# A decoder step on one core: w_in streamed in 14 pieces and in two passes, sample's pages requested earlier, planner's due times changed

## Chip, cores and metric
The kernel runs on one core of a Trainium2 chip. The metric is the device time of one launch in microseconds (us), median of several runs.

## What is computed (the reference, cut)
A decoder layer for 1024 prompt tokens and 32 sample tokens (8 sequences of 4), all in float32, width 1024:

```
h = rms_norm(x) @ w_in                        # 1024 x 3400: qa ka va qi ki wi | qr kr vr gr
rope on qa, ka, qi, ki and on qr, kr
sc = sum_h wi * relu(qi_h . ki);  keep the top 256 keys of each token
att = softmax(qa . ka over the kept keys) @ va
ret = chunkwise retention(qr, kr, vr) with a carried state, group norm, silu(gr)
x1 = x + [att, ret] @ w_out
n = rms_norm(x1);  q = n @ w_q;  top 16 x top 16 sub-keys -> 16 experts per head, 8 heads
y = x1 + sum over 128 experts of gate * gelu(u_e . n) * v_e
out = rms_norm(y)
```

Each token uses 128 experts, and each expert's row (u and v) has 8 KB. The sample tokens have their own caches (2048 keys each, in pages) and retention states.

## The kernel before
**Tiles.** The prompt is 8 tiles of 128 tokens (0 to 7), and the sample tokens are tile 8, called SAMPLE. The kernel first projects all nine tiles, in the order PROJECTED = 1, 2, ... 8, 0. All of w_in (13.9 MB) lies in the SBUF tensor `weights`. For each tile SP loads x (`load_x`), PE transposes it (L831) and multiplies it with w_in in seven groups of up to 512 columns (L858), ACT copies the groups out with a scale, DVE rotates (`rotate`, L1253 to L1258), PE transposes the keys (L840, L841), and SP stores the row block h into DRAM (`h_scratch`). Tile 0 comes last, and its h stays in `Hb`.

**Chains.** After that each tile t goes through a *front* (indexer scores, 32 rounds of `topk` at L1351 and L1352, attention, retention, `mixT`) and a *back* (w_out at L970, norm, `peerq` at L996, `keys` at L1012, `top`, `best`, `pick`). When `pick` has ended, the semaphore `chosen` is raised (L1479). Then come the *units* of the tile: POOL gathers one expert row for each of 128 tokens (1 MB, L1838) into one of 8 slots of `ring`. DVE takes the dot product (L1489), ACT makes gelu, gate and a diagonal matrix (L1748 to L1758), and PE adds the scaled row into `yacc` (`sums`, L1033). PE's `seed` (L1023) begins each tile's accumulation. A prompt tile has 64 units of 2 rows, SAMPLE has 16. `finish` ends a tile. `ring` lies in the same SBUF bytes as the upper half of w_in, so no unit can start before the projection has ended.

**Order.** All engines follow one list, which `make_schedule` writes when the kernel is built. It simulates PE ("P") and DVE ("D") with the costs and lags in the `Step` entries. Among the steps of an engine that are ready within NEAR = 0.4 us of the first, it takes the one with the earliest due time:

```
fronts = [Stream(front_steps(t), (t - 2) * PERIOD - LEAD, PERIOD) for t in range(TILES + 1)]
backs = [Stream(back_steps(t), (t - 1) * PERIOD, 0.9 * PERIOD) for t in range(TILES + 1)]
...
yield "D", at, t * PERIOD + PERIOD * k / units(0), "unit"
```

PERIOD is 400 us, LEAD 150 us. A stream's due times are spread over its length in proportion to cost + 0.3. In the plan the arrival of a unit's two rows takes 5.24 us (ROW = 2.62). A back of tile t needs `seed` of tile t-1. The short results of PE go round four PSUM banks in the order of the list, and each engine's instructions run strictly in that order.

**Sample.** Front 8 turns 8 gathered pages of indexer keys into scores (`sscores`), ranks 2080 scores in 32 rounds, and then turns pages of K (`slogits`) and V (`svalue`), two buffers for each kind. Each page is requested at the step that needs it, after the page two before it has been read.

## Time and profile before
| | |
|---|---|
| median of 3 runs | 3703.0 us (3694.38 to 3703.91) |
| profiled execution | 3710.33 us, of which span 3708.5 us |
| busy in the span | PE 3159.0 us (85%), DVE 2593.8 (70%), ACT 1249.3 (34%), POOL 1245.5 (34%) |
| DMA | 1242.28 MB, 1128.34 MB of them expert rows and pages gathered by POOL |
| HBM rate in most slices after the 7th | 372 to 421 GB/s |

The page divides the span into 40 slices of 92.7 us. An engine's busy time counts its own instructions. For every wait the profile names the engine or transfer that ended it.

### The profile page before, as it was taken

The numbers are of one execution on the slowest core, as the hardware profiler recorded it, in microseconds if no ns is written. First come the engines' busy times: TensorE is split into PE (matmuls) and PEld (weight loads), VectorE is DVE, ScalarE is ACT, GpSimd is POOL, SyncE is SP. The second block draws the span as 40 slices with busy tenths as digits, with TensorE's granted clock in tenths as the row PEclk, the third lists the DMA queues.
The fourth block names the chain that finished last, engine by engine and source line by source line (L and its number), as shares of the span: only waits on it lengthen the run. The fifth ranks groups of instructions, "written<-read, shape, count | busy, mean of one in ns | idle before, by whom it ended". The sixth has DMA issues, their size and how long they took to land.

```text
span 3708.5 us, 31960 instructions
## 1 busy us (share of the span) xinstructions
PE 3159.0 (85%) x9551; PEld 1549.9 (42%) x9551; DVE 2593.8 (70%) x6052; ACT 1249.3 (34%) x3568; POOL 1245.5 (34%) x1084
## 2 busy tenths in 40 slices
PE   9999875988898889888987899789887389897876
PEld 4444453543354335434543454345433234343421
DVE  2222248788968898889889988998746988444645
ACT  1111122353245325432642264236232033332322
POOL 0000002444344434443443344344342034433432
PEclk9999977999999999999999999999898689998999
DMA  5111215999999999999999999999998179999998
GB/s 205 54 50 48 75 65 236 414 421 421 409 402 422 407 411 407 421 412 385 421 418 384 380 390 416 376 372 404 357 407 321 51 289 421 421 381 343 421 421 341
DMA packets 190142, 1242.28 MB, mean 335 GB/s; under 512 B 22672, under 2 KB 27152, under 8 KB 50640
## 3 DMA queue, kind: packets, MB, share of 16 engines
q0 software_dynamic: 155520, 1128.34, 74.7%
q1 hardware_dynamic: 34448, 111.89, 7.9%
q8 instruction: 77, 1.26, 0.1%
q14 instruction: 97, 0.79, 0.1%
HBM read 1218.76 MB, written 20.72 MB: 334 GB/s over the span
## 4 chain that ended last, share of the span: by engine, by line
PE 46%; DVE 25%; DMA 22%; issue 3%; ACT 2%; POOL 1%; SPq 0%; ACTq 0%; DVEq 0%; POOLq 0%
PE yacc L1033 24%; DMA weights<-in_uv,eid 20%; PE bank L858 11%; DVE weights L1489 8%; DVE kv L1352 5%; DVE tiny L1351 4%; PE bank L996 3%; PE bank L946 1%; PE bank L922 1%; DVE weights L1218 1%; PE bank L970 1%; POOL weights L1838 1%; PE bank L937 1%; ACT diag L1758 1%; PE bank L1012 1%
## 5 line engine op out<-in xcount | busy, mean ns | idle before, releaser
L1033 PE MATMUL yacc<-weights,diag 128*128 128x512 f32 (+1 forms) x4224 | 1985.3, 619 | 270.7 <-ACT diag L1758 270.2
L1838 POOL DMA_INDIRECT weights<-in_uv,eid x1056 | 1220.0, 1155 | 2405.2 <-PE yacc L1033 1740.2
L1489 DVE CUSTOM_DVE_ANT_0 weights<-weights,xn 128x1024 f32<-128x1024 f32 x1056 | 1273.8, 1224 | 598.0 <-DMA weights<-in_uv,eid 585.1
L1033 PEld LDWEIGHTS yacc<-weights,diag 128*128 128x128 f32 (+1 forms) x4224 | 795.3, 194 | 1346.9 <-issue 899.3
L1748 ACT ACTIVATE gl<-hv 128x2 f32<-128x2 f32 x528 | 107.2, 203 | 1557.8 <-DVE hv L1489 1557.0
L1758 ACT ACTIVATE diag<-main,coef 128x128 f32<-128x128 f32 x1024 | 357.4, 394 | 67.0 <-PE yacc L1033 50.7
L1751 ACT ACTIVATE coef<-gl,gate 128x1 f32<-128x1 f32 x1056 | 253.4, 287 | 17.3
L1351 DVE MAX8 tiny<-kv 128x8 f32<-128x384 f32 (+6 forms) x224 | 245.0, 1094 | 3.0
L1352 DVE MATCH_REPLACE8 kv<-tiny,kv 128x384 f32<-128x384 f32 (+6 forms) x224 | 241.6, 1079 | 0.0
L858 PE MATMUL bank<-weights 128*128 128x512 f32 (+1 forms) x560 | 232.1, 577 | 3.6 <-DMA weights<-in_w_in 3.6
L858 PE MATMUL bank<-weights,mid 128*128 128x512 f32 (+3 forms) x448 | 183.1, 570 | 0.0
L858 PEld LDWEIGHTS bank<-weights 128*128 128x128 f32 x560 | 107.1, 192 | 126.6 <-issue 120.5
L996 PEld LDWEIGHTS bank<-weights 128*128 128x128 f32 x1152 | 142.2, 202 | 17.7 <-issue 12.0
L996 PE MATMUL bank<-weights 128*128 128x128 f32 (+1 forms) x1152 | 143.0, 286 | 3.5 <-ACT weights L1710 3.5
L1253 DVE TENSOR_TENSOR weights<-Hb,weights 128x80 f32<-128x80 f32 (+2 forms) x15 | 5.8, 389 | 194.1 <-ACT tinya L1638 193.7
L970 PE MATMUL bank<-weights 128*128 128x512 f32 (+1 forms) x288 | 137.1, 614 | 3.1 <-DMA weights<-in_w_out 1.4
L858 PEld LDWEIGHTS bank<-weights,mid 128*128 128x128 f32 (+1 forms) x448 | 75.8, 170 | 105.6 <-issue 102.0
L1422 DVE FIND_INDEX8 weights<-weights 128x8 uint32<-128x128 f32 (+1 forms) x396 | 109.1, 287 | 0.0
L1253 DVE TENSOR_TENSOR weights<-spare,weights 128x80 f32<-128x80 f32 (+5 forms) x12 | 4.6, 386 | 142.2 <-ACT tinya L1638 141.9
L1418 DVE MAX8 weights<-weights 128x8 f32<-128x128 f32 (+1 forms) x396 | 96.1, 284 | 2.0 <-ACT weights L1734 0.8
L984 PE MATMUL bank<-main,xn 128*128 128x128 f32 (+1 forms) x72 | 14.0, 360 | 97.8 <-DVE xn L1405 97.8
L1710 ACT ACTIVATE weights<-bank 128x512 f32<-128x512 f32 (+1 forms) x45 | 24.7, 558 | 204.2 <-PE bank L984 111.4
(244 smaller groups left out, 2407.0 us busy)
## 6 DMA issues: line engine op xcount, KB each, us to landing
weights<-in_w_out SPq DMA_DIRECT2D x72, 512.0 KB, 9.7
weights<-in_uv,eid POOLq DMA_INDIRECT x1056, 11.6
weights<-in_w_in SPq DMA_DIRECT2D x6, 2048.0 KB, 19.4
Hb<-h_scratch SPq DMA_DIRECT2D x7, 1700.0 KB, 10.5
h_scratch<-Hb SPq DMA_DIRECT2D x4, 1700.0 KB, 5.5
h_scratch<-spare SPq DMA_DIRECT2D x3, 1700.0 KB, 5.5
nw<-in_wffn SPq DMA_DIRECT2D x9, 512.0 KB, 9.0
nw<-in_wfin SPq DMA_DIRECT2D x9, 512.0 KB, 15.2
```

Source lines behind the costliest of these rows:

```text
L858: mm = nc.tensor.matmul(b[0:R, 0:w], xT[p % 2][:, k, 0:R], win[:, k, 512 * n:512 * n + w], start=(k == 0), stop=(k == KC - 1))
L970: mm = nc.tensor.matmul(b[0:R, :], mixT[:, k, 0:R], wout_sb[i % 4][:, 512 * (k - k2):512 * (k - k2 + 1)], start=(k == 0), stop=(k == KC - 1))
L996: mm = nc.tensor.matmul(b[:, (h % 4) * R:(h % 4 + 1) * R], wq_sb[:, k, h * P:(h + 1) * P], nT[:, k, 0:R], start=(k == 0), stop=(k == KC - 1))
L1033: mm = nc.tensor.matmul(yacc[0:W, 512 * j:512 * (j + 1)], diag[:, n % 4, 0:W], ring[:, n % RING, D + 512 * j:D + 512 * (j + 1)], start=Fal ...
L1351: link(V.max(tiny[0:R, 40:48], a))
L1352: link(V.match_replace(a, tiny[0:R, 40:48], a, CHOSEN))
L1422: ins = V.max_index(idxs[:, half], vals[:, half], a)
L1489: ins = V.tensor_tensor_reduce(u, u, xn[:, t % 2, :], 1.0, 0.0, ALU.mult, ALU.add, hv[:, n % RING:n % RING + 1])
L1748: A.activation(gl[:, c:c + PAIR], hv[:, c:c + PAIR], ACT.Gelu).then_inc(gelu_ready, 1)
L1751: ins = A.activation(coef[:, c + s:c + s + 1], gl[:, c + s:c + s + 1], ACT.Copy, scale=gates[:, PAIR * k + s:PAIR * k + s + 1])
L1758: A.activation(diag[:, n % 4, 0:W], select[:, 0:W], ACT.Copy, scale=coef[:, n % RING:n % RING + 1]).then_inc(diag_ready, 1)
L1838: pool.indirect_dma_start(dst, None, table, bass.IndirectOffsetOnAxis(ap=ids, axis=0)).then_inc(s, 16)
```

## The change
1. w_in is laid out in DRAM in 14 pieces (13 of 256 columns, one of 72), each contiguous for a partition, and streamed twice through three buffers of 1 MB. In the first pass each piece is multiplied with tiles 0 and 1. In the second pass each is multiplied with tiles 2 to 8. x of all tiles is transposed in the first pass and stays in SBUF. Tile 0's h stays in `Hb`; the pieces of the others go through five small buffers `hc`, are rotated there piece by piece, and are stored (1 KB for a token).
2. The second pass is a stream of the planner, due at 1e5 on PE, so that every ready step of fronts and backs 0 and 1 goes ahead of a piece. Units of any tile, and fronts from 2 on, wait for the end of the second pass.
3. Sample's indexer pages have four buffers (two of them in `Hb`), four are requested at `swi`, and pages of K and V are requested as soon as the buffer is free. Front 8's due times are spread over 1.3 periods. Some lags change: `sscores` 8.0 to 2.0, `swiT` 0.3 to 12.0, the last `slogits` 4.0 to 1.2.

```
+COLS = [(c, 256) for c in range(0, 1280, 256)] + [(1280, 72)] + [(c, 256) for c in range(1352, 3400, 256)]
...
+def project_steps():
+    steps, late = [], None
+    for n in range(PIECES):
+        for t in range(FIRST, TILES + 1):
+            steps.append(Step("piece", t, n, "P", 3.5 if n != 5 else 1.7, 0, 0.7))
+            if late:
+                steps.append(Step("rotate", late[0], late[1], "D", 2.2 if 6 <= late[1] < ROTATED else 1.4 if late[1] < 6 else 0.0, 2, 0.3))
...
-    s = [("project", t, p) for p, t in enumerate(PROJECTED)]
+    s = [("rows", 0, 0), ("rows", 1, 0)]
+    for n in range(PIECES):
+        s.append(("piece", 0, n))
...
+        s.append(("piece", 1, n))
+        s.append(("rotate", 1, n))
...
+        if n + 2 <= TILES:
+            s.append(("rows", n + 2, 0))
...
+    fronts = [Stream(front_steps(t), (t - 2) * PERIOD - LEAD, PERIOD if t < TILES else LAST * PERIOD) for t in range(TILES + 1)]
...
+    project.due = [1e5 if e.on == "P" else -1e6 for e in project.steps]
...
-        if t in chosen:
+        if t in chosen and projected:
...
+            def load_piece(j):
+                n = j % PIECES
+                c0, w = COLS[n]
+                if j >= 3:
+                    filled(sp, ("proj", FIRST - 1 if j - 3 < PIECES else TILES, (j - 3) % PIECES))
+                sp.dma_start(wch[j % 3][:, 0:KC * w], w_in[:, KC * c0:KC * (c0 + w)]).then_inc(wch_in[j % 3], 16)
...
+            def swi(t, part):
+                pool.wait_ge(gi_ready, 1)
+                pool.wait_ge(gated, TILES + 1)
+                pool.wait_ge(wi_spread, 1)
+                ik_page(0)
+                ik_page(1)
+                pool.wait_ge(states_out, 16)
+                ik_page(2)
+                ik_page(3)
```

## Rows read from the trace of the kernel before

**Rows 1.** The page: span, busy times, rate in 40 slices of 92.7 us.
```profile
span 3708.5 us, 31960 instructions
PE 3159.0 (85%) x9551; PEld 1549.9 (42%) x9551; DVE 2593.8 (70%) x6052; ACT 1249.3 (34%) x3568; POOL 1245.5 (34%) x1084
...
GB/s 205 54 50 48 75 65 236 414 421 421 409 402 422 407 411 407 421 412 385 421 418 384 380 390 416 376 372 404 357 407 321 51 289 421 421 381 343 421 421 341
```

**Rows 2.** Windows: stretch, length, PE, PEld, DVE, ACT, POOL busy, clock, DMA share, GB/s.
```profile
50.00:100.00 50.00, 50.00 (x130) 23.71 (x129) 10.37 (x39) 7.55 (x17) 0.00 (x0) 1.00 0.14 51
434.00:604.00 170.00, 104.20 (x484) 79.04 (x484) 103.26 (x422) 46.55 (x110) 3.18 (x4) 0.73 0.25 92
```

**Rows 3.** Timeline of PE, projection: start, duration, instructions, idle before.
```profile
12.49 48.92 PE L858 MATMUL bank<-weights 128*128 128x512 f32 x112 [3.56 <-DMA weights<-in_w_in]
61.25 1.04 PE L831 MATMUL bank<-main,weights 128*128 128x128 f32 x8
...
388.40 45.78 PE L858 MATMUL bank<-weights 128*128 128x512 f32 x112
...
441.76 0.47 PE L840 MATMUL bank<-main,Hb 128*128 128x128 f32 x1 [7.34 <-DVE xn L1277]
```

**Rows 4.** Timeline of PE, chain of tiles 0 and 1.
```profile
499.69 7.03 PE L970 MATMUL bank<-weights 128*128 128x512 f32 x16
...
520.33 7.36 PE L996 MATMUL bank<-weights 128*128 128x128 f32 x64
...
536.78 3.62 PE L1012 MATMUL bank<-keysT,weights 128*128 128x256 f32 x16
540.24 0.55 PE L922 MATMUL bank<-kv,mid 128*128 128x64 f32 x4
```

**Rows 5.** Waits of POOL: total us, times, longest.
```profile
POOL weights L1838 <- PE yacc L1033: 1740.2, 882, 94.1
POOL weights L1838 <- DVE gate L1479: 599.5, 1, 599.5
```

**Rows 6.** DMA view from 600 us to the end.
```profile
DMA packets 172004, 1194.37 MB, mean 384 GB/s; under 512 B 20080, under 2 KB 20112, under 8 KB 33708
```

**Rows 7.** Windows cut at the seeds of tiles 0, 6, 7 and 8.
```profile
596.00:2754.00 2158.00, 1898.51 (x5835) 954.03 (x5833) 1810.63 (x4233) 870.89 (x2450) 920.62 (x781) 0.96 0.99 402
2754.00:3255.60 501.60, 378.01 (x1162) 175.09 (x1158) 368.41 (x623) 147.66 (x424) 158.89 (x143) 0.87 0.77 307
3255.60:3619.00 363.40, 298.81 (x872) 137.35 (x871) 185.80 (x382) 101.19 (x344) 141.84 (x132) 0.94 0.97 391
3619.00:3708.50 89.50, 61.27 (x130) 13.53 (x128) 45.51 (x96) 19.31 (x77) 23.97 (x24) 0.92 0.82 338
```

**Rows 8.** Windows: the unit stretch before the sample's ranking, and one part.
```profile
600.00:1600.00 1000.00, 875.93 (x2603) 430.42 (x2602) 823.21 (x2002) 406.95 (x1164) 436.54 (x375) 0.96 1.01 413
1600.00:2780.00 1180.00, 1042.17 (x3292) 532.44 (x3293) 997.54 (x2251) 470.57 (x1310) 494.31 (x416) 0.95 0.97 393
...
2200.00:2500.00 300.00, 262.67 (x773) 131.34 (x772) 273.61 (x533) 108.82 (x318) 126.47 (x106) 0.94 0.97 389
```

**Rows 9.** Timeline of POOL around its longest wait.
```profile
2853.26 0.94 POOL L1838 DMA_INDIRECT Hb<-in_cache_k,gi  x1 [0.30 <-issue]
2948.28 1.81 POOL L1838 DMA_INDIRECT weights<-in_uv,eid  x1 [94.08 <-PE yacc L1033]
```

**Rows 10.** Timeline of DVE: first and last of 20 ranking rounds without a unit.
```profile
2834.39 2.32 DVE L1351 MAX8 tiny<-kv 32x8 f32<-32x2080 f32 x1
...
2927.95 2.30 DVE L1352 MATCH_REPLACE8 kv<-tiny,kv 32x2080 f32<-32x2080 f32 x1
```

**Rows 11.** DMA issues of the page: count, KB each, us to landing.
```profile
weights<-in_w_in SPq DMA_DIRECT2D x6, 2048.0 KB, 19.4
...
h_scratch<-Hb SPq DMA_DIRECT2D x4, 1700.0 KB, 5.5
```

**Rows 12.** Line L1479, which raises `chosen`: durations, first and last start.
```profile
L1479 DVE TENSOR_TENSOR gate<-gate,tiny x9: 192/292/293, 598.7 to 3495.8; 128x128 f32<-128x128 f32 x8, 128x32 f32<-128x32 f32 x1
```

More of the change, by code:

```diff
@@ L34 @@
 SAMPLE = TILES
[L35 removed]
+COLS = [(c, 256) for c in range(0, 1280, 256)] + [(1280, 72)] + [(c, 256) for c in range(1352, 3400, 256)]
+PIECES = len(COLS)
+ROTATED = 10
+FIRST = 2
+HCS = 5
 HA, HD, KVH = 8, 64, 2
@@ L119, in claims @@
     nch = (t + 4) // 4
-    if what == "project":
-        if part == 0:
-            names += [("xT", t, g) for g in range(2)]
-        if part < TILES:
-            names += [("xT", PROJECTED[part + 1], g) for g in range(2)]
-        names += [("proj", t, n) for n in range(7)]
-        if part:
-            names.append(("keysT", PROJECTED[part - 1]))
-        if part == TILES:
-            names.append(("keysT", t))
+    if what == "rows":
+        names += [("xT", t, g) for g in range(2)]
+    elif what == "piece":
+        names.append(("proj", t, part))
+    elif what == "keep":
+        names.append(("keysT", t, part))
     elif what == "turn":
@@ L277, in front_steps @@
             if g:
-                steps += [Step("slogits", t, (b, c), "P", 2.0, 1, 1.2 if c < 5 else 4.0) for b in range(4, 8) for c in range(6)]
+                steps += [Step("slogits", t, (b, c), "P", 2.0, 1, 1.2) for b in range(4, 8) for c in range(6)]
             for c in range(6):
@@ L367, in arrival @@
     def arrival(t, k):
-        free = chosen[t] + LATENCY
+        n0 = SLOTS * t + PAIR * k
+        if any(n >= 0 and n not in summed for n in range(n0 - 4, n0 - 4 + PAIR)):
+            return None
+        free = max(chosen[t], projected[0]) + LATENCY
         for n in range(SLOTS * t + PAIR * k - RING, SLOTS * t + PAIR * (k + 1) - RING):
@@ L424, in make_schedule @@
             start = max(clock[on], start)
-        if kind in ("front", "back"):
-            stream = fronts[front] if kind == "front" else backs[back]
+        if kind in ("front", "back", "project"):
+            stream = project if kind == "project" else fronts[front] if kind == "front" else backs[back]
             e = stream.head()
@@ L477, in build @@
     short, long = psum_plan(schedule), long_plan(schedule)
+    kept_no = {e[1:]: k for k, e in enumerate(e for e in schedule if e[0] == "keep")}
+    pieces = [e[1:] for e in schedule if e[0] == "piece" and e[1]]
+    piece_no = {e: k for k, e in enumerate(pieces)}
+    turned_at = {e: k for k, e in enumerate(e for e in pieces if e[1] < ROTATED)}
+    stores = [0] * HCS
+    stored_by = []
+    for k, (t, n) in enumerate(pieces):
+        stores[k % HCS] += 1 + 2 * (n == 2) + (n == 5)
+        stored_by.append(stores[k % HCS])
     score_no = {n[1:]: k for k, n in enumerate(n for n in short if n[0] == "score")}
@@ L678, in build @@
         g_used = sem("g_used")
+        ik_in = [sem(f"ik_in{i}") for i in range(4)]
         smax_ready = sem("smax_ready")
@@ new lines, in piece @@
+            def piece(t, n):
+                R = rows(t)
+                c0, w = COLS[n]
+                act.wait_ge(x_scaled, t + 1)
+                if t == 0:
+                    dst = Hb[:, c0:c0 + w]
+                else:
+                    k = piece_no[(t, n)]
+                    dst = hc[k % HCS][0:R, 0:w]
+                    if k >= HCS:
+                        act.wait_ge(hc_out[k % HCS], 16 * stored_by[k - HCS])
+                        u, m = pieces[k - HCS]
+                        if m in (2, 5):
+                            act.wait_ge(keys_kept, kept_no[(u, m)] + 1)
+                b = filled(act, ("proj", t, n))
+                release(A.activation(dst, b[0:R, 0:w], ACT.Copy, scale=rx[0:R, t:t + 1]), ("proj", t, n))
@@ new lines, in keep_keys @@
+            def keep_keys(t, n):
+                R = rows(t)
+                b = filled(act, ("keysT", t, n))
+                if t == SAMPLE:
+                    dst = knew[:, 0 if n == 2 else 1, :]
+                else:
+                    dst = (kT if n == 2 else kiT)[:, t * P:(t + 1) * P]
+                release(A.activation(dst, b[:, 0:R], ACT.Copy), ("keysT", t, n))
+                released(act, ("keysT", t, n))
+                A.activation(tinya[0:1, 0:1], tinya[0:1, 1:2], ACT.Copy).then_inc(keys_kept, 1)
```

401 lines of the change are left out of this document (216 added, 185 removed).

## The prediction
> **What bounds the kernel now.** I began with the rate in the 40 slices [rows 1]. For six slices the core moves 50 to 75 GB/s after a short burst, and from the eighth slice on it moves about 421 GB/s or a little less, with a hole of 51 GB/s in the 32nd. So the kernel has two stages, one without expert rows and one that is made of them. The timeline of PE [rows 3] says what the first stage is: w_in's products start at 12.49 us, follow each other without idle time and end at 434 us, one tile every 46.7 us (12.49 to 388.40 is eight tiles and 376 us). DVE has only 10.4 us of work in 50 us there and DMA 51 GB/s [rows 2]. From 434 to 604 us nothing is full: PE is busy for 104 of 170 us at a mean clock of 0.73, DVE for 103 us [rows 2]. This is the chain of tile 0 with part of tile 1's, each step waiting for the one before. POOL's waits close the argument: its first row gather waits 599.5 us, for the choice of tile 0's experts [rows 5].
>
> The second stage moves 1194.4 MB from 600 us on [rows 6]. At 421 GB/s, the rate of the full slices, that takes 2837 us, and the stretch lasts 3108 us. So 271 us are lost. The windows say where: 1600 to 2780 us runs at 393 GB/s, which loses 78 us, while DVE is 91% busy in its densest part [rows 8]. The period of tile 6's units lasts 501.6 us and that of tile 7's 363.4 us, against 360 us for each of tiles 0 to 5 [rows 7]. Inside tile 6's period POOL waits 94.1 us in one piece [rows 5, 9], and in that time DVE runs 20 ranking rounds of the sample (2834.39 to 2930.3 us) without taking up a unit [rows 10]. The reason is the list. Front 8 is due from 2250 to 2650 in the planner's time. Its work before `topk` is 151 of 509 (costs plus 0.3), and with `topk` 369, so the 32 rounds are due from 2369 to 2540, and the units of tile 6 from 2400 to 2800. Rounds that are ready late go first until the dues meet.
>
> **The change, part by part.** *PE's work until the first gather.* Columns are the same. An instruction 256 wide starts every 216 ns (536.78 to 540.24 us for 16 [rows 4]); the change has 13 x 16 = 208 of them for a tile, 44.9 us, and 16 that are 72 wide. Nothing shows 72 columns. Below, it is 72/256 of 216 ns, 1.0 us in all; above, the 115 ns of a 128-wide one (7.36 us for 64 [rows 4]), 1.8 us. I take 1.5. With 0.9 us for transposes (46.7 less 45.8 [rows 3]) a tile costs 47.3 us, nine cost 426 instead of 420, and the projection alone would end at about 12.5 + 426 + 1 = 439 us.
>
> *What now lies inside it.* Chains 0 and 1. From the loops, tile 0 has some 232 instructions of at most 128 columns (0.115 us), 16 of 256 (0.216), and 36 of 512 with the seed (0.44): 26.7 + 3.5 + 15.8 = 46 us. Tile 1 up to `chosen` has 240, 32 and 32: 27.6 + 6.9 + 14.1 = 49 us. So PE has 439 + 95 = 534 us of work before the last piece. PE was idle for 66 of the 170 us of rows 2. Now pieces of 3.5 us fill such gaps, but where the real lag is longer than the planner's, PE waits as before. Below nothing, above 66 us twice, since back 1 is now inside too. I take 30 us. The stores of the last pieces must land, 5.5 us as a store of h did [rows 11]. The first gather then starts at 570 us, with bounds 540 and 672. Before it was 600. So most of the chain's 170 us is hidden, yet the time to the first gather falls by only 30 us, because the chains' PE work doesn't vanish and back 1's is added.
>
> A page bears on this. The rows show PE at 0.73 of full speed in the chain and at 1.00 in dense projection [rows 2]. The Trainium skill, TensorE: Matmul & The Clock Gate, part 1, says that idle throttles the array and activity releases it. By that rule the chains' steps run at 2.4 GHz among pieces, as my 95 us assume; at 1.2 GHz they would be up to 95 us more. The trace agrees where it is dense.
>
> *What else is added there.* DVE: rotations and scales are the same work in smaller parts, 10.4 us in 46.7 [rows 2], plus DVE's chain work; PE isn't delayed beyond the 30 us. In the first pass a piece serves two tiles, so PE takes 1 MB every 6.9 us. Before, 2 MB took 19.4 us to land with seven such loads in flight [rows 11], which is already over 100 GB/s at the worst; the need is 152 GB/s and DMA did 205 GB/s over the first slice, most of whose second half was idle [rows 1]. SP issues the load of piece n+2 behind the store of piece n-1 of tile 1, which waits for DVE: some 5 us late against 13.8 us of lead. Hidden; without the cover it costs up to 5 us for each of 14 pieces. In the second pass a piece serves 24 us. The small stores (1 KB a token) have five buffers, 17 us, against 5.5 us. Hidden too. Behind SP's waits stand those stores, and behind a late store ACT's copy and then a PSUM bank: this is a part of the 30 us.
>
> The Trainium skill, DMA: Bandwidth & Descriptors, section Bandwidth, speaks against cutting w_in: it asks for 1 MiB or more in a transfer for three quarters of the peak. By that rule the pieces are just large enough; the trace here shows only 2 MB ones.
>
> *Tiles 0 to 5.* Their units take 2158 us [rows 7]. DVE loses back 1 and part of front 1 from this stretch, which is near the average load of a back. More important, units start later in the planner's time: tile 6's first unit stood at about 160 + 6 x 336 = 2176, ahead of its due time 2400, and stands now at about 445 + 2016 = 2461, behind it (445 is 330 for the pieces and 115 for the chains by the planner's costs). Units that are behind go before fronts and backs, and that is what keeps DMA full. Nothing says how much of the 78 us comes back: 0 below, 78 above. I take 25. Front 2 can't start before the pieces end, but tiles 0 and 1 have 670 us of units ready.
>
> *Tile 6.* The rounds are due from 2404 to 2627 (2250 plus 520 x 151/509 and 520 x 369/509), so they start together with tile 6's units and alternate with them. The prefetched pages let `sscores` end earlier and use idle time of DVE. But the work stays. In this period DVE is busy for 368.4 us [rows 7], and 307 GB/s for 501.6 us are 154 MB, 366 us at 421 GB/s. Two resources with 368 us each don't overlap perfectly: at DVE's 91% of rows 8 it is 404 us, and I add 20 us because back 7, the ranking and the units are due together. 425 us, bounds 370 and 500. Saved 76 us.
>
> *Tile 7 and SAMPLE.* 363.4 and 89.5 us, unchanged [rows 7]. The last `chosen` was raised at 3495.8 us [rows 12], over 100 us before SAMPLE's seed at 3619 us. Front 8 ends later by up to 120 us of due time, which this slack about covers.
>
> **The sum.** First seed at 566 us (the old 596 less 30), then 2158 - 25 = 2133, 425, 363, 90: 3577 us of span, 1.8 us more on the clock, 3579 us. The profiled execution took 3710.3 us, its median run 3703.0 us. I keep **3578 us** for the median, 3.4% less.
>
> **Rivals.**
> 1. *Both gains larger.* Chains hidden with hardly a stall (first gather at 545) and tile 6 near its floor (385), 50 us back in tiles 0 to 5: 3710 - 55 - 116 - 50 = 3489 us, or 3465 to 3510. For it: DVE is idle half the time after 3100 us. Against: DVE at 91% already.
> 2. *Only one gain.* Tile 6 stays DVE's (480), or front 8 now ends so late that SAMPLE's units wait 50 us, and the rest stands: 3630 to 3690 us. For it: front 8's 255 us of DVE work are due beside back 7.
> 3. *Slower.* PE's strict order. Four PSUM banks go round; a piece that claims the bank of a logit waits until DVE has softened it, and DVE stands behind rotations and `top`. If all gaps of both chains stay open (132 us instead of 30), the first gather is at 672 us and the time 3680 us. It decides from 700 us on, when 130 us of delay eat up the other gains. If each of the 98 pieces of the second pass also waits 0.7 us for a bank, the first gather is at 740 us and the time 3748 us. Against: the four-bank round already serves the projection of before without idle time on PE [rows 3].
> 4. *No difference.* The chain merely moves: first gather at 600 us and another burst of DVE elsewhere in place of the ranking's. 3695 to 3710 us.
>
> **How the numbers follow.** Forecast (3510 to 3630 us) 0.56, rival 1 0.13, rival 2 0.17, rival 3 0.10, rival 4 0.04. A measurement of this kernel tells about 0.3%, 11 us, from no change. Faster is the first three, 0.86; within 0.3% 0.04; slower 0.10. The range leaves out the lower end of rival 1 and nearly all of rivals 3 and 4: 3480 to 3690 us.
>
> **What would show it.** Right: PE dense from 13 us to some 565 us at a clock near 1.00 with L970 and L996 instructions between pieces; POOL's first wait 560 to 590 us, ended by a store or the last piece and no longer by the choice of tile 0's experts; POOL's longest wait after it under 30 us; DVE alternating rounds and dot products; the seed of tile 7 some 425 us after that of tile 6. Wrong: PE idle in front of pieces for DVE or a transfer (rival 3); the old hole in the rate with the same rounds in it; a new wait of POOL for the last `chosen` (rival 2); units of tiles 0 to 5 still at 360 us a tile.

## The result and the profile after

The changed kernel takes 3643.0 us (median of 4 runs, 3640.41 to 3645.56) against 3703.5 us of the kernel before on the same chip. The ratio is 0.984, 95% interval 0.9828 to 0.9853. It is faster by 60 us, inside the predicted range of 3480 to 3690 us, but the gain is a little less than half of the forecast 125 us. The profiled execution took 3640.41 us, with a span of 3638.6 us.

The page of the changed kernel, first its span and busy times, then the rate in 40 slices of 91 us and two groups of transfers:

```profile
span 3638.6 us, 34869 instructions
...
PE 3151.5 (87%) x10559; PEld 1700.6 (47%) x10559; DVE 2630.1 (72%) x6430; ACT 1264.1 (35%) x3630; POOL 1250.0 (34%) x1084
...
GB/s 197 178 104 73 103 69 282 380 422 421 415 417 421 418 387 419 421 413 392 421 414 383 386 385 421 364 377 405 377 391 312 278 312 327 418 381 364 399 422 342
...
weights<-in_w_in SPq DMA_DIRECT2D x26, 1024.0 KB, 5.0
...
h_scratch<-weights SPq DMA_DIRECT2D x91, 128.0 KB, 1.7
```

Set this beside [rows 1]. The slice of 51 GB/s is gone, but in its place stand four slices of 278 to 327 GB/s. The first stage is still six slices long. The moved bytes rose by w_in's second pass.

The windows give the account. The first rows are the projection, then come the periods cut at the seeds, and last 50 us pieces of the new shallow hole (columns as in [rows 2]):

```profile
0.00:568.18 568.18, 540.06 (x2694) 445.23 (x2694) 270.81 (x1325) 122.54 (x330) 0.20 (x4) 0.98 0.34 117
...
382.00:568.00 186.00, 182.28 (x865) 144.34 (x862) 76.22 (x328) 25.19 (x52) 0.00 (x0) 1.00 0.25 84
...
928.50:2725.90 1797.40, 1588.16 (x4969) 800.52 (x4967) 1485.88 (x3438) 726.96 (x2048) 768.48 (x648) 0.96 0.99 401
2725.90:3185.30 459.40, 374.61 (x1109) 171.70 (x1106) 362.98 (x612) 138.31 (x408) 150.61 (x138) 0.90 0.84 329
3185.30:3548.20 362.90, 303.51 (x902) 137.87 (x902) 184.71 (x380) 106.96 (x354) 147.11 (x135) 0.95 0.97 393
3548.20:3638.60 90.40, 61.10 (x132) 13.80 (x132) 46.88 (x98) 20.27 (x81) 26.04 (x24) 0.95 0.83 342
...
2650.00:2700.00 50.00, 34.08 (x97) 14.79 (x95) 25.56 (x51) 14.38 (x46) 20.19 (x20) 0.86 1.01 421
2700.00:2750.00 50.00, 45.78 (x178) 19.87 (x179) 17.34 (x39) 20.31 (x50) 14.27 (x15) 0.93 0.73 282
2750.00:2800.00 50.00, 37.49 (x86) 15.53 (x85) 39.27 (x41) 9.31 (x27) 10.42 (x11) 0.83 0.88 344
2800.00:2850.00 50.00, 36.66 (x85) 15.51 (x84) 48.89 (x63) 12.53 (x39) 13.80 (x13) 0.86 0.78 296
2850.00:2900.00 50.00, 48.53 (x220) 29.42 (x219) 49.52 (x54) 16.07 (x50) 20.27 (x17) 1.00 0.89 338
2900.00:2950.00 50.00, 37.21 (x89) 15.51 (x87) 49.52 (x71) 14.39 (x45) 17.89 (x17) 0.93 0.82 335
2950.00:3000.00 50.00, 32.24 (x63) 12.58 (x64) 49.52 (x101) 14.26 (x43) 10.78 (x11) 0.81 0.68 251
...
3100.00:3150.00 50.00, 40.02 (x97) 15.95 (x98) 24.43 (x40) 17.39 (x56) 17.45 (x17) 0.90 1.01 422
```

PE is dense up to 565 us. The clock is 0.98 over the whole projection and 1.00 from 382 us on, where the chain before had 0.73 [rows 2]. Tile 6's period is 459.4 us long instead of 501.5, and those of tile 7 and SAMPLE stayed within 1 us [rows 7]. Inside tile 6's period DVE is 98 to 99% busy for four pieces while the rate is 251 to 338 GB/s; just before (2650 to 2750 us) and after (3100 us) DVE is idle for about half of the time or more.

POOL's waits of the changed kernel, and the line that raises `chosen` (L1479 before, L1567 now):

```profile
POOL weights L1924 <- PE yacc L1099: 1603.1, 864, 23.6
POOL weights L1924 <- issue: 639.2, 192, 567.7
```

```profile
L1567 DVE TENSOR_TENSOR gate<-gate,tiny x9: 193/292/293, 382.6 to 3461.3; 128x128 f32<-128x128 f32 x8, 128x32 f32<-128x32 f32 x1
```

Tile 0's experts are chosen at 382.6 us instead of 598.7 [rows 12], yet POOL's first gather waits until 567.7 us, and no longer for the choice. The wait of 94.1 us [rows 5] is now one of 23.6.

DVE's longest wait in tile 6's period lies ahead of the ranking, and POOL's timeline says what stands behind it:

```profile
2757.98 1.23 DVE L1577 CUSTOM_DVE_ANT_0 weights<-weights,xn 128x1024 f32<-128x1024 f32 x1 [24.54 <-DMA weights<-in_uv,eid]
...
2743.08 0.94 POOL L1924 DMA_INDIRECT kv<-in_cache_k,gi  x1 [21.44 <-PE bank L1170]
```

DVE waits 24.5 us for expert rows. POOL requests none of them for 21.4 of these, because a page of K comes first in its order, and the buffer of that page is free only when PE has read the indexer page in it (L1170). Right behind the pages it requests four rows without a wait, so their slots were free. A page that is requested ahead can thus hold up the rows behind it. No run tried the other order.

All kernels of this study in one table, in us. Each ratio is taken to runs of the kernel before on the same chip; their medians lay between 3699.6 and 3703.7 us, and the 3703.5 of the first row are those beside the changed kernel. "First" is the first gather. The columns after it are the stretches from there to tile 6's seed (all units of tiles 0 to 5), tile 6's period, tile 7's, and SAMPLE to the end. "Units" is the sum of the first three stretches. The stretches come from one profiled execution each: kernels with the same list agree in them within 3 us. SAMPLE's seed in the kernel before is at 3617.6 us, where [rows 7] cut at 3619.0, so its last two periods are 362.0 and 90.9 us here. LAST is the number of periods over which front 8's due times are spread.

| kernel | first | tiles 0-5 | tile 6 | tile 7 | units | SAMPLE | time | ratio to before, interval |
|---|---|---|---|---|---|---|---|---|
| before | 599.9 | 2154.2 | 501.5 | 362.0 | 3017.7 | 90.9 | 3703.5 | |
| changed | 568.2 | 2157.7 | 459.4 | 362.9 | 2980.0 | 90.4 | 3643.0 | 0.984 (0.9828-0.9853) |
| old due times | 568.0 | 2150.1 | 505.5 | 356.0 | 3011.6 | 89.8 | 3669.1 | 0.991 (0.9893-0.9926) |
| projection alone | 568.2 | 2145.3 | 501.0 | 355.2 | 3001.5 | 90.0 | 3662.1 | 0.9897 (0.988-0.9913) |
| sample alone | 599.6 | 2159.0 | 457.6 | 363.9 | 2980.5 | 90.8 | 3672.0 | 0.9919 (0.9902-0.9935) |
| half of sample's rounds | 567.5 | 2159.3 | 413.6 | 360.1 | 2933.0 | 90.6 | 3594.9 | 0.9716 (0.9699-0.9733) |
| half of the prompt's rounds | 568.5 | 2122.2 | 476.3 | 364.4 | 2962.9 | 90.0 | 3620.0 | 0.9772 (0.9753-0.979) |
| units 100 earlier | 567.9 | 2126.6 | 463.6 | 412.8 | 3003.0 | 89.9 | 3664.3 | 0.9894 (0.9873-0.9914) |
| units 100 earlier, PERIOD 425 | 568.9 | 2116.5 | 470.1 | 410.3 | 2996.9 | 89.9 | 3654.9 | 0.9859 (0.9836-0.9882) |
| before, units 300 earlier | 594.1 | 2148.2 | 444.0 | 419.7 | 3011.9 | 90.8 | 3697.6 | 0.9983 (0.9971-0.9994) |
| units 100 earlier, tiles 0-5 only | 569.9 | 2124.7 | 518.6 | 362.0 | 3005.3 | 90.3 | 3667.8 | 0.9907 (0.989-0.9924) |
| the same, x of tile 1 first | 560.1 | 2126.0 | 517.6 | 360.8 | 3004.4 | 90.6 | 3659.3 | 0.9886 (0.987-0.9903) |
| units 100 earlier, LAST 1.0 | 568.3 | 2125.3 | 500.4 | 362.3 | 2988.0 | 90.7 | 3654.0 | 0.9872 (0.9856-0.9889) |
| pieces due first | 601.9 | 2153.1 | 462.1 | 362.5 | 2977.7 | 89.8 | 3669.9 | 0.9919 (0.9898-0.994) |
| **changed, x of tile 1 first** | 563.6 | 2155.1 | 459.3 | 362.2 | 2976.6 | 90.3 | 3633.1 | 0.9814 (0.9798-0.9829) |
| the same, LAST 1.6 | 561.1 | 2155.6 | 432.9 | 390.2 | 2978.7 | 89.8 | 3637.0 | 0.9829 (0.9812-0.9846) |

First gather, units and SAMPLE add up to the span. Between before and changed that is -31.7 + 3.5 - 42.1 + 0.9 - 0.5 = -69.9 us, and 3708.5 - 3638.6 = 69.9. By the medians the gain is 60 us, since the profiled execution of before was 7 us above its median and that of the changed kernel 3 us below.

### The profile page after: what moved, and what is told of

Its sections match the earlier page's. It is cut to its first block, busy times and chain, and to the rows that moved or that the text cites. A ratio compares the mean times of both kernels' runs of the same rounds, so it can differ in the third digit from the quotient of the medians.

```text
span 3638.6 us, 34869 instructions
## 1 busy us (share of the span) xinstructions
PE 3151.5 (87%) x10559; PEld 1700.6 (47%) x10559; DVE 2630.1 (72%) x6430; ACT 1264.1 (35%) x3630; POOL 1250.0 (34%) x1084
## 4 chain that ended last, share of the span: by engine, by line
PE 46%; DVE 26%; DMA 21%; ACT 4%; issue 2%; POOL 1%; SPq 0%; ACTq 0%; POOLq 0%; DVEq 0%
PE yacc L1099 22%; DMA weights<-in_uv,eid 20%; PE bank L917 11%; DVE weights L1577 10%; DVE kv L1440 5%; DVE tiny L1439 5%; PE bank L1062 3%; PE bank L1036 1%; PE bank L988 1%; PE bank L1012 1%; DVE weights L1284 1%; POOL weights L1924 1%; ACT diag L1844 1%; PE bank L1003 1%; PE bank L1078 1%
## 5 line engine op out<-in xcount | busy, mean ns | idle before, releaser
L1577 DVE CUSTOM_DVE_ANT_0 weights<-weights,xn 128x1024 f32<-128x1024 f32 x1056 | 1272.5, 1224 | 678.5 <-DMA weights<-in_uv,eid 666.1
L917 PE MATMUL bank<-weights 128*128 128x256 f32 (+2 forms) x1792 | 389.5, 377 | 0.0
L1844 ACT ACTIVATE diag<-main,coef 128x128 f32<-128x128 f32 x1024 | 356.3, 394 | 31.7 <-PE yacc L1099 15.2
L917 PEld LDWEIGHTS bank<-weights 128*128 128x128 f32 (+1 forms) x1792 | 316.1, 184 | 64.2 <-issue 8.6
L1439 DVE MAX8 tiny<-kv 128x8 f32<-128x384 f32 (+6 forms) x224 | 244.9, 1093 | 2.5
L1440 DVE MATCH_REPLACE8 kv<-tiny,kv 128x384 f32<-128x384 f32 (+6 forms) x224 | 241.6, 1079 | 0.0
L1726 ACT ACTIVATE weights<-bank,rx 128x256 f32<-128x256 f32 (+2 forms) x112 | 51.8, 462 | 340.8 <-PE bank L917 340.8
L1062 PEld LDWEIGHTS bank<-weights 128*128 128x128 f32 x1152 | 137.0, 197 | 16.8 <-issue 12.2
L1036 PE MATMUL bank<-weights 128*128 128x512 f32 (+1 forms) x288 | 134.6, 606 | 7.8 <-DVE h L1485 7.8
L1321 DVE TENSOR_TENSOR diag<-weights 128x32 f32<-128x32 f32 (+6 forms) x80 | 18.1, 226 | 124.5 <-ACT weights L1726 123.5
L1036 PEld LDWEIGHTS bank<-weights 128*128 128x128 f32 (+1 forms) x288 | 52.6, 185 | 79.5 <-issue 79.2
L1577 DVE DVE_READ_ACCUMULATOR2_ANT hv<- 128x1 f32 x1056 | 86.2, 82 | 0.0
L988 PEld LDWEIGHTS bank<-kv,mid 128*128 128x128 f32 x576 | 73.8, 192 | 25.8 <-issue 23.8
```

The lines of the kernel that those rows point to most:

```text
L917: mm = nc.tensor.matmul(b[0:R, 0:w], xT[t][:, k, 0:R], wch[j % 3][:, k * w:(k + 1) * w], start=(k == 0), stop=(k == KC - 1))
L988: mm = nc.tensor.matmul(o[:, g * HD:(g + 1) * HD], mid[:, m % 2, k * P:(k + 1) * P], vall[:, kt, HD * (g % 2):HD * (g % 2) + HD], start=(k ...
L1036: mm = nc.tensor.matmul(b[0:R, :], mixT[:, k, 0:R], wout_sb[i % 4][:, 512 * (k - k2):512 * (k - k2 + 1)], start=(k == 0), stop=(k == KC - 1))
L1062: mm = nc.tensor.matmul(b[:, (h % 4) * R:(h % 4 + 1) * R], wq_sb[:, k, h * P:(h + 1) * P], nT[:, k, 0:R], start=(k == 0), stop=(k == KC - 1))
L1439: link(V.max(tiny[0:R, 40:48], a))
L1440: link(V.match_replace(a, tiny[0:R, 40:48], a, CHOSEN))
```

## The experiments

### Which part brings tile 6's gain?

*Old due times.* Everything of the change stays, the early page requests too; only the Step costs of sample and LAST go back:

```
-Step("swiT", t, 0, "D", 1.6, 1, 12.0)]      +Step("swiT", t, 0, "D", 1.6, 1, 0.3)]
-"sscores" ... 2.0 if b < NB else 1.2        +"sscores" ... 8.0 if b < NB else 1.2
-"slogits" ... 1.2                           +"slogits" ... 1.2 if c < 5 else 4.0
-LAST = 1.3                                  +LAST = 1.0
```

> The changed kernel with front 8 due over one period again and the three old lags; the pages are still requested ahead. Theory A (the spread due times let rounds of the ranking alternate with units, and that is what shortened tile 6's period from 501.5 to 459.4 us): the period goes back to 490 to 510 us and the kernel takes 3675 to 3695 us. Theory B (the pages requested ahead did it, since DVE no longer idles for them before the ranking): the period stays within 8 us of 459 and the kernel within 10 us of 3643.

Measured: 3669.1 us, and tile 6's period is back at 505.5 us with the pages still requested ahead. Its windows of tile 6, of tile 7 and of the ranking rounds:

```profile
2718.10:3223.60 505.50, 383.06 (x1173) 175.05 (x1174) 370.91 (x627) 150.11 (x431) 161.01 (x143) 0.87 0.77 310
3223.60:3579.60 356.00, 299.47 (x869) 136.04 (x870) 184.65 (x380) 100.16 (x340) 144.78 (x131) 0.95 0.98 396
2804.80:2975.20 170.40, 87.58 (x330) 44.69 (x328) 168.28 (x132) 35.77 (x89) 28.98 (x27) 0.76 0.42 157
```

The third row is the old hole: for 170 us DVE ranks and the core moves 157 GB/s. So the due times and lags removed it (theory A; the time is 6 us below its interval), and the requests ahead brought nothing to this period by themselves. LAST and the lags are not separated by this run; two pairs of runs further below differ in LAST alone, and the lags were never changed alone.

*Projection alone.* The new projection, with all of sample's part (pages, lags, LAST) as before.

> The changed kernel with everything of the sample as before (due times, lags, two page buffers, each page requested at the step that needs it): only the projection in two passes is left of the change. Both theories: first gather at 568 us, tile 6's period 500 us, time 3672 us, 32 us under the kernel before, because only the earlier first gather is left. Theory C (the gains are not separate, a later plan also moves the ranking): 3645 to 3660 us.

*Sample alone.* The kernel before, with sample's part and the changed rule of `arrival` (a unit is listed only when the sums of the rows four before it are):

```
+        if any(n >= 0 and n not in summed for n in range(n0 - 4, n0 - 4 + PAIR)):
+            return None
```

> The kernel before with only the sample's part of the change (due times, lags, pages ahead; and the rule that a unit is not listed before the sums two units back, which the new order of requests needs). If the two parts add up: first gather at 600 us, tile 6's period 460 us, time 3703 - 40 = 3663 us. If the sample's part works only with units that are behind their due times: 3690 to 3703 us.

Measured: 3662.1 and 3672.0 us, gains of 41 and 31 us, where 32 and 40 were expected. The two parts work in different stretches: the first gather moves with the projection alone (568.2 against 599.6 us), tile 6's period with sample's part alone (501.0 against 457.6 us). Together they give 60 us, less than the 72 of the sum. The missing part lies in tiles 0 to 5 and tile 7: the projection alone has 2145.3 and 355.2 us there, 9 and 7 below the kernel before, and with sample's part beside it 2157.7 and 362.9, as before. The run with old due times has the same list as the projection alone, entry for entry, and differs from it in the early page requests and their buffers only. It takes 3669.1 us against 3662.1, its four times lie above all four of the other, and it has 4.8, 4.5 and 0.8 us more in tiles 0 to 5, tile 6 and tile 7. So early requests alone cost some 7 us instead of gaining. The rest of what is missing came with the due times and lags, and was not taken apart.

### How much of tile 6's period is DVE's work?

*Half of sample's rounds.* Rounds 1, 3, 5 ... of `topk` are left out in front 8 only, so the sample keeps fewer keys:

```
+                if t == SAMPLE and part % 2:
+                    return
```

The planner counts these rounds as nothing.

> The changed kernel without every second of the sample's 32 ranking rounds (so only 128 keys are taken; 16 x 4.76 = 76 us of DVE work are gone). Theory D (tile 6's period is set by DVE, which is 99 percent busy from 2800 to 3000 us): the period shrinks by 60 to 76 us, to about 390 us, and the kernel to about 3575 us. Theory E (the period is set by the order of the list or by the transfers of pages and rows, whose floor I put at 366 us with stalls): it shrinks by less than 30 us, the time to 3620 us or more.

*Half of the prompt's rounds.* The same for tiles below SAMPLE, and not for SAMPLE.

> The changed kernel without every second ranking round of the prompt tiles 2 to 7 (128 keys instead of 256; the planner is told so). That takes some 170 us of DVE work out, 35 us of it in tile 5's period, where front 7 is ranked. Theory F (tiles 2 to 5 are stretched from 342 to 391 us by DVE's load, not by the order of the list): the periods of tiles 3, 4 and 5 shrink to 340 to 360 us, 45 us in all, time about 3590 us. Theory G (they are stretched by PE or by DMA traffic that isn't expert rows): less than 15 us in all, 3625 us or more.

Measured: without 16 of sample's rounds (2.31 + 0.08 + 2.30 us each, 75 us in all) tile 6's period is 413.6 us, 46 less, and the time 48 us less. Its windows of tile 6, and two of the 50 us pieces:

```profile
2726.80:3140.40 413.60, 362.90 (x1118) 168.06 (x1114) 290.22 (x565) 141.08 (x412) 159.03 (x141) 0.93 0.91 370
...
2800.00:2850.00 50.00, 45.62 (x154) 21.87 (x153) 44.76 (x65) 17.47 (x52) 27.96 (x21) 0.93 0.95 389
2850.00:2900.00 50.00, 47.13 (x191) 26.42 (x189) 38.79 (x43) 17.51 (x51) 18.23 (x18) 1.00 0.82 332
```

Some 60% of what is taken from DVE comes off the period. That is neither all of it, as if DVE alone set the length, nor nothing, as if transfers did. The pieces show DVE at 78 to 90% and the rate at 332 to 389 GB/s, so with half the rounds the two share the limit, and the result lies between theories D and E. Without half of the prompt's rounds DVE has 131 us less to do in tiles 1 to 5, and tiles 0 to 5 give 36 us: there DVE is only a part-time limit, and this result too lies between the two theories. Tile 6's period is 17 us longer in that run, although DVE is busy for the same 363.0 us in it. Its ranking starts 58 us after tile 6's seed instead of 39, and DVE is idle for 44 us of them instead of 28, which is nearly all of the 17 us.

### Do late units go first? (tiles 0 to 5)

*Units 100 earlier.* The due times of all units on DVE are set 100 us earlier:

```
-                yield "D", at, t * PERIOD + PERIOD * k / units(0), "unit"
+                yield "D", at, t * PERIOD - 100.0 + PERIOD * k / units(0), "unit"
```

> The changed kernel with the due time of every unit 100 us earlier, so that a unit that is ready goes before nearly every step of fronts and backs. My prediction said that units behind their due times keep DMA full and gave 25 us for it in tiles 0 to 5. If the priority of units is what is missing there: tiles 0 to 5 take 30 us less than the 2157 us that follow from the first gather, time about 3615 us. If the loss doesn't depend on priority: within 8 us of 3643.

*Before, units 300 earlier.* The same in the kernel before with 300 us, with the rule of `arrival`.

> The kernel before with the due time of every unit 300 us earlier (and the rule that a unit isn't listed before the sums two units back). The same question without the projection's change: priority is what is missing: 3670 to 3680 us, tile 6's ranking begins later and alternates with units from its first round; it isn't: 3695 to 3705 us.

*Units 100 earlier, PERIOD 425.*

> The changed kernel with units due 100 us earlier and PERIOD 425 instead of 400 us, which makes fronts and backs still less urgent against units that are late. A version meant to beat both: 3600 to 3615 us if priority of units matters, 3643 if it doesn't, over 3660 us if fronts and backs now come so late that a tile's experts are not chosen when its units could start.

*Units 100 earlier for tiles 0 to 5 only*: `- (100.0 if t < 6 else 0.0)`.

> The changed kernel with units of tiles 0 to 5 due 100 us earlier, those of tiles 6 to 8 due as in the changed kernel. With all units earlier, tiles 0 to 5 won 31 us and tile 7's period lost 50. Theory H (what units win, fronts and backs owe, and the debt is DVE work that falls due in tile 6's period): tiles 0 to 5 win 31 us again, tile 6's period grows by 20 to 30 us, time 3635 to 3645 us. Theory I (tile 7's loss came from the late choice of SAMPLE's experts alone, there is no debt): 3610 to 3620 us.

*Units 100 earlier, LAST 1.0.*

> The changed kernel with all units due 100 us earlier and front 8 due over one period instead of 1.3. If tile 7's longer period (412.8 against 362.9 us) came from front 8 being late: it goes back to 365 to 380 us, with tile 6's at 480 to 500 us, time 3645 to 3660 us. If it came from the back of SAMPLE behind units: it stays at 400 us or more, time 3665 us or more.

Measured: the four changed kernels with earlier units save 31 to 41 us in tiles 0 to 5, so the 25 us that I had forecast can be had there. In the kernel before, 300 us gave only 6 us there (2154.2 to 2148.2); why so little was not tried. But the sum of all units is longer than the changed kernel's 2980.0 us each time: 3003.0, 2996.9, 3005.3 and 2988.0. Against the changed kernel the regained time is a debt, paid back in tiles 6 and 7 with 8 to 25 us on top. None of the times that I expected from more priority came: 3615 us (measured 3664.3), 3600 to 3615 (3654.9), and 3635 to 3645 by the debt (3667.8), which was right in kind and half as large as the real one. In the kernel before, tile 6 falls to 444.0 and tile 7 rises to 419.7, and their sum, 863.7 us, is the 863.5 of before: there the due times only move the loss, and the time of 3697.6 us is in the interval for no effect (3695 to 3705). LAST alone, 1.3 against 1.0 with units 100 earlier, also moves time between the two: tile 6 463.6 against 500.4, tile 7 412.8 against 362.3, nearly as expected. Here the kernel with 1.0 has the lower ratio (0.9872 against 0.9894, with intervals that overlap) and 15 us less in the units. With the units' own due times 1.3 was part of the gain, though only together with the lags. This suggests that the best due times of one stream depend on those of the other.

The windows of the run with earlier units for tiles 0 to 5, around the start of the sample's ranking (2808 us, against 2765 in the changed kernel), show how it is paid:

```profile
2694.60:3213.20 518.60, 388.02 (x1203) 177.86 (x1203) 373.89 (x638) 149.31 (x433) 162.24 (x150) 0.87 0.79 311
...
2700.00:2750.00 50.00, 34.94 (x92) 15.41 (x92) 21.96 (x47) 10.86 (x37) 17.82 (x18) 0.80 0.91 360
2750.00:2800.00 50.00, 44.66 (x180) 19.52 (x180) 9.87 (x16) 17.69 (x43) 12.54 (x13) 0.97 0.76 286
2800.00:2850.00 50.00, 16.83 (x56) 6.87 (x54) 45.84 (x38) 6.66 (x15) 8.43 (x9) 0.73 0.54 212
2850.00:2900.00 50.00, 35.88 (x133) 19.26 (x134) 48.92 (x66) 15.23 (x45) 14.12 (x12) 0.83 0.54 192
```

The ranking starts 114 us after tile 6's seed instead of 39, and as it starts the rate falls to about 200 GB/s. From the seed to the ranking DVE is idle for 75 us, in the changed kernel for 28. DVE's work in tile 6's period grew by only 11 us (363.0 to 373.9), the period by 59, so these 47 us are nearly all of the rest. What is lost is overlap, not work: DVE stands idle before the ranking and is full in it. In this stretch DVE waits for rows, and POOL, which has to request them, waits 57 us ahead of its requests of sample's pages (21 us in the changed kernel). That this is because steps of front 8 were pushed behind units is how I read it: its first indexer page is requested 12 us after tile 6's seed (2706.9 us), and 68 us before it in the changed kernel (2658.3 us).

### What sets the end of the projection?

*Pieces due first.* The second pass goes ahead of all fronts and backs on PE:

```
-    project.due = [1e5 if e.on == "P" else -1e6 for e in project.steps]
+    project.due = [-1e6 for e in project.steps]
```

> The changed kernel with the pieces of the second pass due before everything on PE, so that chains 0 and 1 run only where no piece is ready. My step: chains 0 and 1 hide in the second pass because they go first, and PE's work until the last piece is the sum of both. With pieces first, the pieces end some 50 us earlier, the chain of tile 0 ends later, and the first gather waits for the choice of tile 0's experts as before: 590 to 610 us, time 3665 to 3685 us. If the order on PE is of no account: 568 us and 3643 us.

Measured: the first gather is at 601.9 us, where it was before the change, and waits again for the choice of tile 0's experts (L1567), as in [rows 5]; the time is 3669.9 us. Both are as expected. POOL's waits and PE's window from 400 to 600 us in this kernel:

```profile
POOL weights L1924 <- DVE gate L1567: 601.5, 1, 601.5
```

```profile
400.00:600.00 200.00, 150.88 (x725) 117.12 (x724) 80.55 (x330) 45.63 (x106) 0.00 (x0) 0.84 0.15 51
```

The gaps of the chain are open again: PE is busy for 151 of 200 us. Thus the 32 us of the changed kernel come from interleaving chains and pieces with the chains ahead, not from streaming w_in.

*x of tile 1 first.* In the changed kernel PE waits 5.5 us for the first x and 6.8 us for that of tile 1 (PE's timeline of the changed kernel; the third group is tile 0's first piece):

```profile
5.51 1.94 PE L906 MATMUL bank<-main,weights 128*128 128x128 f32 x8 [5.51 <-DMA weights<-in_x_p]
14.26 1.97 PE L906 MATMUL bank<-main,weights 128*128 128x128 f32 x8 [6.81 <-DMA weights<-in_x_p]
16.02 4.81 PE L917 MATMUL bank<-weights,mid 128*128 128x256 f32 x16
20.67 3.62 PE L917 MATMUL bank<-weights 128*128 128x256 f32 x16
24.12 1.04 PE L906 MATMUL bank<-main,weights 128*128 128x128 f32 x8
...
56.35 1.90 PE L917 MATMUL bank<-weights,mid 128*128 128x72 f32 x16
58.09 1.95 PE L917 MATMUL bank<-weights 128*128 128x72 f32 x16
```

SP issues x of tile 1 behind three pieces of 1 MB. The edit swaps them:

```
             load_x(0)
+            load_x(1)
             for j in range(3):
                 load_piece(j)
-            load_x(1)
```

It was made first on the kernel with earlier units for tiles 0 to 5, then on the changed kernel itself.

> The last kernel with the load of tile 1's x issued ahead of the first three pieces of w_in. PE waited 6.8 us for it after its first eight transposes, and everything up to the first gather is PE's work in a row. First gather 5 to 7 us earlier than in the last kernel, and the time by the same 5 to 7 us, if the projection is PE's from start to end; no difference if something else sets its end.

> The changed kernel with one edit: the load of x of tile 1 is issued ahead of the first three pieces, not behind them. Theory P (PE's work sets the end of the projection, and idle time before it is added to the first gather one for one; the debt theory says that what comes after it keeps its periods): as in the same edit on the kernel with early units, the first gather comes 8 to 10 us sooner, at 558 to 560 us, tiles 0 to 5 keep 2157 us in sum, tile 6's period 457 to 462, and the time is 3632 to 3637 us. Rival Q (the gain was an accident of that other list, or is given back in tile 6 as the earlier units were): the time stays at 3640 to 3646 us.

Measured: on the first, the first gather comes 9.8 us sooner and the span is 10.4 us shorter. On the changed kernel they are 4.5 and 8.1 us, and the time is 3633.1 us: ratio 0.9814 (0.9798 to 0.9829) against 0.984 (0.9828 to 0.9853) of the changed kernel. This version beats the kernel before, and the changed kernel too: the intervals just touch, but its five times end at 3635.3 us and the other's four begin at 3640.4. Its first product starts at 10.17 us instead of 16.02:

```profile
5.40 3.65 PE L906 MATMUL bank<-main,weights 128*128 128x128 f32 x16 [5.40 <-DMA weights<-in_x_p]
10.17 3.69 PE L917 MATMUL bank<-weights,mid 128*128 128x256 f32 x16 [1.12 <-issue]
```

The start is 5.9 us sooner, and PE's waits for x fell by as much (12.3 to 6.3 us). The first gather comes 4.5 us sooner, less than the 8 to 10 that I expected; the time of 3633.1 us is as expected. Three kernels with this edit have the same list up to the first gather, and have it at 563.6, 561.1 and 560.1 us, while the two without it have 568.2 and 569.9. So the edit gives some 6 to 7 us there, and a single execution tells it to 2 or 3 us. The other 3.4 us of the span lie in the units (2976.6 for 2980.0), and that is within what equal lists differ by.

### Would more spreading help?

*LAST 1.6* instead of 1.3, with x of tile 1 first.

> As the kernel with x of tile 1 ahead, and front 8's due times spread over 1.6 periods instead of 1.3 (rounds due from 2440 to 2797 us in the planner's time instead of from 2404 to 2694). With 1.0 tile 6 took 505.5 us, with 1.3 459.4. Theory R (density: what tile 6 loses is DVE at 99% over 240 us, and a thinner spread moves a part of the rounds into the last 85 us of its period, where DVE is half idle): tile 6's period falls to 435 to 450, tile 7's stays within 5 us of 363, the time is 3610 to 3628 us. Theory S (sum: tile 6 is limited by what DVE has to do from the start of front 8 to the end of tile 6, and the spread only decides the share of the units): tile 6 450 to 460 and tile 7 or SAMPLE longer by as much, since the sample's experts are then chosen late; the time stays within 6 us of the kernel with x ahead alone or is up to 40 us longer.

Measured: the sum rule (theory S) held, though tile 6's period fell by more than either theory said. It falls by 26.4 us, tile 7's rises by 28.0, and the time, 3637.0 us, is that of the kernel with x first within what the intervals tell. The windows of tiles 6 and 7 and the rounds' row (32 of them, first and last start):

```profile
2716.70:3149.60 432.90, 355.44 (x1035) 163.76 (x1031) 359.98 (x610) 127.02 (x385) 143.91 (x133) 0.91 0.89 343
3149.60:3539.80 390.20, 336.35 (x977) 157.30 (x976) 186.90 (x385) 118.64 (x377) 146.80 (x139) 0.91 0.92 374
...
3000.00:3050.00 50.00, 37.54 (x78) 14.80 (x78) 49.31 (x108) 16.16 (x43) 12.70 (x13) 0.83 0.74 278
```

```profile
L1439 DVE MAX8 tiny<-kv x32: 2309/2310/2316, 2767.0 to 3055.7; 32x8 f32<-32x2080 f32 x32
```

The rounds last until 3056 us instead of 3000, DVE stays full to there, and what the units of tile 6 gain those of tile 7 lose. So from 1.3 to 1.6 this lever brings nothing more; between 1.0 and 1.3 nothing was tried. (The expectation has the ends of the due times too late: by the planner's code the rounds are due to 2627 us with 1.3, as the prediction had it, and to 2714 with 1.6.)

## Why the prediction was right and wrong

**First gather: right, by two errors that cancel.** Forecast 570 us, measured 568.2. I had 12.5 us of start, 426 + 95 us of PE work, 1 + 30 us of stalls and 5.5 us for the last store. PE's work measured 540 us, not 521. A piece of 256 columns took 3.46 us as worked out (20.67 to 24.12), a group of 16 products of 72 columns took 1.74 us (56.35 to 58.09), near my upper bound, and these come to 13 x 9 x 3.46 + 9 x 1.74 = 420 us. If each instruction is counted from its start to the next one's, PE's 540 us are 431 for w_in's products, 10 for transposes of x, 3 for those of keys and 95 for the chains (an estimate, since the ends in the profile are modelled). So the count of 95 from the loops was right. What I had too small is w_in (418 without transposes) and the transposes, 8 us against 14: eight tiles in 376 us [rows 3] are 47.0 us each and not 46.7, and the keys' are in none of it. Idle time was less: 28 us in all, against 49 by my terms (12.5 + 1 + 30 + 5.5). The two errors, 19 us too little work and 21 too much idle time, cancel by luck. PE's waits up to 568 us are

```profile
PE bank L906 <- DMA weights<-in_x_p: 12.3, 2, 6.8
PE bank L946 <- ACT spare L1751: 4.5, 2, 2.3
```

and the store of the last piece ends it 3 us after PE. Rival 3, where the chain's gaps stay open, needs PE idle for over 100 us; it was idle for 28 in all. The sentence that the chains' steps run at full speed among pieces nearly held: the granted clock was 1.00 from 382 to 568 us, with back 1 in it, and 0.95 from 195 to 382 us, with tile 0's back in it, where the chain before had 0.73 [rows 2]. The Trainium skill, TensorE: Matmul & The Clock Gate, part 1, says that activity releases the throttle; the trace agrees.

**Tiles 0 to 5: wrong.** The failed step is "units that are behind go before fronts and backs, and that is what keeps DMA full", with its 25 us. The stretch took 2157.7 us against 2154.2. The forecast condition was there: in the planner's time tile 6's first unit stands at 2627, 227 behind its due time. (Before, it stood at 2341 and not at 2176 as I had worked out, and the units of tiles 0 to 3 were already late.) DVE even had less to do in tiles 1 to 5, 1485.9 us in 1797 where the same stretch of before, of 1799 us, has 1517.7. It brought nothing, because fronts and backs became late with the units, and the list compares due times: tile 4's first unit went from 21 us ahead of its due time to 271 behind, and front 6, which is listed next to it, from 6 us behind to 298. Both moved by 292 us. (These times are the planner's own, from `make_schedule` of both kernels.) When units were really moved ahead in the changed kernel, 31 to 41 us came back, so lateness had not given them that priority. And it would not have been a gain of the kernel: tiles 6 and 7 returned more than that in each of these runs. A term for this stretch alone was the wrong kind of term.

**Tile 6: right in mechanism, too large in size.** The forecast mechanism, rounds that alternate with units by their due times, is what DVE's timeline of the changed kernel shows (L1439 and L1440 are rounds, L1577 is a dot product):

```profile
2847.74 2.30 DVE L1440 MATCH_REPLACE8 kv<-tiny,kv 32x2080 f32<-32x2080 f32 x1
2850.07 1.28 DVE L1577 CUSTOM_DVE_ANT_0 weights<-weights,xn 128x1024 f32<-128x1024 f32 x1
...
2852.43 2.31 DVE L1439 MAX8 tiny<-kv 32x8 f32<-32x2080 f32 x1
```

Compare [rows 10], where no unit stood between rounds. The Trainium skill, Perfetto Trace Analysis, Tensor Engine Instruction, says in passing that DVE is a strict FIFO. The trace agrees: a dot product behind a round waits for it, whether its row is there or not, so only the list could mend this, as the run with old due times showed.

The mis-sized term, and the second step that failed, is "at DVE's 91% of rows 8 it is 404 us, and I add 20 us". The period took 459.4 us, so DVE was 79% busy in it (363.0 of 459.4). The groups of DVE in that period (busy us, mean ns of one, idle us before it and what ended it) say what the other 21% are:

```profile
L1577 DVE CUSTOM_DVE_ANT_0 weights<-weights,xn 128x1024 f32<-128x1024 f32 x128 | 153.2, 1225 | 89.9 <-DMA weights<-in_uv,eid 88.6
L1439 DVE MAX8 tiny<-kv 32x8 f32<-32x2080 f32 x32 | 74.0, 2312 | 0.2
L1440 DVE MATCH_REPLACE8 kv<-tiny,kv 32x2080 f32<-32x2080 f32 x32 | 73.5, 2296 | 0.0
```

DVE was idle for 96 us, 89 of them before a dot product whose row hadn't come: 28 of the 96 lie before the ranking and 65 behind it. The two limits took turns. While rounds are ready DVE is 99% busy and the rows wait (251 to 338 GB/s); outside, transfers are the limit and DVE waits. I had taken 91% from a stretch without such a clump [rows 8]. The clump can be thinned (LAST 1.6 did), but then it reaches into tile 7, and the sum of the two periods stays: 822.3 and 821.5 us in two kernels with 1.3, 823.1 with 1.6. From the old due times to 1.3 with the new lags it did fall, from 861.5 to 822.3 us. The bound of 500 was what the kernel does with old due times; the forecast lay 34 us too low inside its bounds.

**Tile 7, SAMPLE, the last choice: right.** 362.9 and 90.4 us against 363.4 and 89.5 forecast. The last `chosen` came at 3461.3 us, 87 us before SAMPLE's seed (122 before), so the slack covered the spread rounds. Rival 2's variant, SAMPLE's units waiting, did not occur.

**The rivals.** The time fell into rival 2's interval (3630 to 3690 us), but only in part by its mechanism: both gains were there, tile 6's at 42 of 76 us, and the third, in tiles 0 to 5, was missing. Rival 2's "tile 6 stays DVE's" is half true, since DVE was full through the ranking. The span missed the forecast by 62 us (3638.6 against 3577): 34 in tile 6, 25 in tiles 0 to 5, 2 at the first gather, and the rest is under 1 us. Rival 3, called slower, was priced at 3680 us, which would still have been faster than the kernel before; the chance of 0.10 for slower goes with its 3748 us alone.

**Left open.** Whether rows requested ahead of the K pages would give DVE its work from 2700 to 2750 us, where it had 17 us of 50; what the lags do without LAST; and why earlier units gain so much less in tiles 0 to 5 of the kernel before.

## What to carry to other kernels

Filling an engine's gaps with streamed work costs the filler's full time on that engine: count busy time first, since here a stretch in which PE had idled for 66 of 170 us was filled, and the first gather came 32 us sooner. When two resources are each nearly full over a stretch, divide by the share that a stretch with the same clump reaches, not by that of a smooth one, and judge a due time by the sum over all periods that it touches, because a period that gets shorter may have handed its work to the next. A due time counts only against the others: when all streams are late by the same amount, no one has gained priority. Before anything else is tuned, look for what the first instruction of the bounding engine waits for: moving one 0.5 MB load ahead of three of 1 MB took 6 us from PE's waits here, and 8 to 10 us from the time.

## What the runs showed of the hardware

- Loads of 1 MB landed in 5.0 us in the median, 1,048,576 bytes in 5.0 us or 210 GB/s each, where 2 MB ones with seven in flight took 19.4 us [rows 11]. PE waited for none of them, only for x.
- Stores of 128 KB in pieces of 1 KB for a token landed in 1.7 us in the median (15.3 at most), and ACT never waited for one up to the first gather, so five buffers were ample.
- A group of 16 products with 72 columns takes 1.74 us, 109 ns each, half of the 216 ns of 256 columns and not 72/256 of it: near the 115 ns of 128 columns [rows 4].
- The granted clock follows what PE does in the ranking too. It was 0.76 over the 170 us in which sample ranked alone (old due times), and 0.81 to 1.00 in the changed kernel's pieces of the same stretch, so the thinner clump also came with a faster PE.
